# A decoder trunk on one core: the first two projection units interleaved, a copy and a square exchanged, and products over 32 rows in the pooling mixer

**Profiler page.** One profiled execution on the slowest core, in us unless ns is written; L12 is line 12 of the kernel. 1 busy time (PEld: TensorE's weight loads), 2 busy tenths in 40 slices (PEclk: granted clock), 3 DMA queues, 4 the chain that ended last, 5 costly groups with the idle time before them and its releaser, 6 DMA issues.

```text
span 1711.7 us, 20220 instructions
## 1 busy us (share of the span) xinstructions
PE 1624.6 (95%) x7870; PEld 1350.8 (79%) x7870; DVE 1522.1 (89%) x1212; ACT 1037.9 (61%) x865; POOL 440.8 (26%) x225
## 2 busy tenths in 40 slices
PE   3999999998999999999999989899999999999992
PEld 3787777887788888888888869788888888888881
DVE  5898977467899999999999988899999999999997
ACT  7521113225777777777777634587777777777762
POOL 2122222223235332222322100014523232222310
PEclk9899999998999999999999999899999999999996
DMA  9799643306999999999999875399999999999986
GB/s 353 229 351 350 238 153 114 153 37 238 408 351 384 383 385 387 387 384 379 384 391 389 324 290 224 118 341 375 386 380 390 383 387 387 379 387 388 382 314 259
DMA packets 130906, 552.89 MB, mean 323 GB/s; under 512 B 28357, under 2 KB 47329, under 8 KB 81657
## 3 DMA queue, kind: packets, MB, share of 16 engines
q1 hardware_dynamic: 97514, 503.30, 77.2%
q0 software_dynamic: 18432, 33.60, 5.2%
q10 hardware_dynamic: 14864, 14.69, 2.5%
HBM read 534.69 MB, written 50.37 MB: 342 GB/s over the span
## 4 chain that ended last, share of the span: by engine, by line
PE 89%; DVE 6%; ACT 3%; DMA 2%; issue 1%; POOL 0%; SPq 0%; DVEq 0%; ACTq 0%
PE ps L1983 13%; PE ps L1986 13%; PE ps L1990 13%; PE ps L2000 7%; PE ps L2003 7%; PE ps L2007 6%; PE ps L1825 3%; PE ps L1826 3%; PE ps L1827 3%; PE ps L1777 3%; PE ps L2033 2%; PE ps L1955 2%; PE ps L1957 1%; PE ps L2133 1%; PE ps L1956 1%; PE ps L1858 1%
## 5 line engine op out<-in xcount | busy, mean ns | idle before, releaser
L1582 DVE TENSOR_TENSOR unit_low<-unit,unit_high 128x2048 fp32r<-128x2048 f32 x384 | 856.8, 2288 | 5.1 <-ACT unit_high L1060 5.1
L1060 ACT ACTIVATE unit_high<-unit 128x2048 fp32r<-128x2048 f32 x384 | 735.5, 1915 | 60.6 <-DMA unit<-in_moe_w_up_dram 21.5
L838 POOL DMA_INDIRECT expert_rows<-y_out,assignment x64 | 224.8, 3513 | 780.4 <-DVE y_out L1611 757.3
L1983 PE MATMUL ps<-unit_high,block_columns_high 128*128 128x512 f32 x1024 | 280.6, 396 | 4.5 <-ACT block_columns_high L982 4.5
L1990 PE MATMUL ps<-unit_high,block_columns_low 128*128 128x512 f32 x1024 | 274.4, 390 | 0.7 <-DVE block_columns_low L1587 0.7
L1986 PE MATMUL ps<-unit_low,block_columns_high 128*128 128x512 f32 x1024 | 274.5, 390 | 0.1
L1986 PEld LDWEIGHTS ps<-unit_low,block_columns_high 128*128 128x128 f32 x1024 | 192.2, 188 | 41.6 <-DVE unit_low L1582 0.5
L1990 PEld LDWEIGHTS ps<-unit_high,block_columns_low 128*128 128x128 f32 x1024 | 192.1, 188 | 41.4 <-DVE block_columns_low L1587 1.2
L1983 PEld LDWEIGHTS ps<-unit_high,block_columns_high 128*128 128x128 f32 x1024 | 188.1, 189 | 40.9 <-ACT block_columns_high L982 5.4
L2000 PE MATMUL ps<-unit_high,act_columns_high 128*128 128x512 f32 x512 | 143.3, 402 | 1.8 <-ACT act_columns_high L1079 1.8
L1079 ACT ACTIVATE act_columns_high<-ps 128x512 fp32r<-128x512 f32 x64 | 38.3, 599 | 172.3 <-PE ps L2033 172.3
(11 more groups left out here) (247 smaller groups left out, 1959.9 us busy)
## 6 DMA issues: line engine op xcount, KB each, us to landing
unit<-in_moe_w_gate_dram SPq DMA_DIRECT2D x128, 1024.0 KB, 7.8
unit<-in_moe_w_up_dram SPq DMA_DIRECT2D x128, 1024.0 KB, 7.4
unit<-in_moe_w_down_dram SPq DMA_DIRECT2D x128, 1024.0 KB, 8.4
cond_w<-in_w_ada_dram SPq DMA_DIRECT2D x80, 512.0 KB, 5.9
y_in<-expert_rows SPq DMA_DIRECT2D x16, 1024.0 KB, 7.1
x_rows<-in_x_dram SPq DMA_DIRECT2D x8, 1024.0 KB, 9.8
cond_w<-in_w_ada_dram SPq DMA_DIRECT2D x8, 1024.0 KB, 11.0
in_w<-in_w_in_even_dram ACTq DMA_DIRECT2D x12, 512.0 KB, 9.5
```

Of the source, the lines that this page charges most:

```text
L838: g.indirect_dma_start(out=y_dram[l], out_offset=bass.IndirectOffsetOnAxis(ap=index, axis=0), in_=src[:, :], in_offset=None, bounds_check= ...
L1060: a.activation(high[k][:, :], raw[i % SLOTS][:, :], ACT.Copy).then_inc(unit_high, 1)
L1582: v.tensor_tensor(low[i % SLOTS][:, :], raw[i % SLOTS][:, :], high[k][:, :].bitcast(F32), ALU.subtract)\
L1983: mm(dst, xT_hi[:, q, :], high[k][:, cols], start=q == 0, stop=False)
```

**Starting point.**

| | before |
|---|---|
| median of three runs | 1717.12 us (1713.53 to 1718.37) |
| the profiled execution's own time | 1713.52 us |
| its span | 1711.7 us |
| mean granted TensorE clock | 0.979 of full |
| TensorE matmul busy | 1624.6 us (95%) |
| TensorE weight load busy | 1350.8 us (79%) |
| VectorE busy | 1522.1 us (89%) |
| ScalarE busy | 1037.9 us (61%) |
| GpSimd busy | 440.8 us (26%) |
| chain that ended last | PE 89%, DVE 6%, ACT 3%, DMA 2%, issue 1% |

**Reference program.**

```python
h = rmsnorm(x, norm_mix_g[l]) * (1 + sc_m) + sh_m
if l % 2 == 0:
    z = h @ w_in_even[i]
    u, v, b_gate, c_gate, x_in = jnp.split(z, split_pts, axis=-1)
    y_a = chunk_sgu(u, v, sgu_norm_g[i], w_spatial[i], b_spatial[i])
    y_b = short_gated_conv(b_gate, c_gate, x_in, conv_w[i])
    y = jnp.concatenate([y_a, y_b], axis=-1) @ w_out_even[i]
else:
    y = pool_mixer(h, w_pool[i], pool_scale[i])
x = x + g_m * y
h = rmsnorm(x, norm_ffn_g[l]) * (1 + sc_f) + sh_f
x = x + g_f * hier_moe(h, ...)
...
def pool_mixer(h, w_pool, pool_scale):
    csum = jnp.cumsum(hf, axis=1)
    for g, win in enumerate(POOL_WINDOWS):
        cg = csum[..., sl]
        lagged = jnp.pad(cg, ((0, 0), (win, 0), (0, 0)))[:, :s]
        pooled = (cg - lagged) / count - hf[..., sl]
        outs.append(pooled.astype(h.dtype) @ w_pool[g])
    return jnp.concatenate(outs, axis=-1) * pool_scale
```

**Modification.** Four things change. Units 0 and 1 are worked through together, unit 1 one column block behind unit 0, and five products whose result nobody reads run ahead of them; VectorE and ScalarE make the first column blocks in another order to suit it, with `piece_high(1)` and `piece_low(1)` behind the first pair of blocks. In the pooling stage ScalarE copies the first pooled columns before it squares tile 1. VectorE makes the rows of tile 1 in two halves, each with its own count of `h_ready`, and TensorE waits for each. The products with `band_prev` contract over the last 32 rows of the tile before and of the band, where it was all 128.

```diff
--- before.py
+++ after.py
@@ -358,6 +358,7 @@
         PT = ps[:, 4 * CH:6 * CH]
         ROWS = [PT, ps[:, 6 * CH:8 * CH]]
         PM = BANK[6]
+        REACH_ROWS = 32
         ORDER = [(0, 0), (1, 0), (0, 1), (1, 1)] + [(w, half) for w in range(2, PIECES) for half in range(2)]
         PL = BANK[7]
         COUNTS = PM[:, NT * NE:(NT + 1) * NE]
@@ -856,7 +857,7 @@
 
             for l in range(LAYERS):
                 if l:
-                    pool.wait_ge(h_ready, NT + 1)
+                    pool.wait_ge(h_ready, NT + 2)
                     pool.wait_ge(x_mixed1, YB + 1)
                     clear_gathered()
                 for s in range(2):
@@ -937,11 +938,11 @@
                     for k in (2 * b, 2 * b + 1):
                         a.activation(h_hi[:, k, tokens], hT[:, k, tokens], ACT.Identity, scale=a_m[:, k:k + 1],
                                      bias=mod_c[:, SH_M, k:k + 1]).then_inc(h_act, 1)
-                    if half == 0 and b == 0:
-                        piece_high(1)
                     act.wait_ge(h_act, 12 * half + 3 * b + 2)
                     a.activation(hT[:, k, tokens], hT[:, k, tokens], ACT.Identity, scale=a_m[:, k:k + 1],
                                  bias=mod_c[:, SH_M, k:k + 1]).then_inc(h_act, 1)
+                    if half == 0 and b == 0:
+                        piece_high(1)
 
             dst = (zT, ybT, yaT)
             for u, (w, half) in enumerate(ORDER):
@@ -1134,17 +1135,22 @@
                 act.dma_start(xn_dram[1][t * P:(t + 1) * P, :], xn[t % 2][:, :]).then_inc(xn_stored[t % 2], 16)
 
             for k in range(NT + 1):
-                if k < NT:
+                def squares():
                     act.wait_ge(combined, k + 1)
                     ch.link(a.activation(y_buf(0, k)[:, 1, :], xr[:, k, :], ACT.Square,
                                          accum_out=ss[:, N_MIX1, k:k + 1]))
                     root(N_MIX1, k, k + 1).then_inc(c_ss, 1)
+
+                if k < NT and k != 1:
+                    squares()
                 if 0 <= k - 1:
                     act.wait_ge(pool_T, k)
                     if k >= 2:
                         act.wait_ge(mixed1_done, k - 1)
                     a.activation(pooledT[:, :, :], PA[0].rearrange("p (k q) -> p k q", q=P), ACT.Copy)\
                      .then_inc(pool_kept, 1)
+                if k == 1:
+                    squares()
                 if 0 <= k - 2:
                     entry_squares(1, k - 2)
                     entry_columns(1, k - 2)
@@ -1226,15 +1232,12 @@
                     dve.wait_ge(h_act, 12 * half + 3 * b + 1)
                     v.tensor_scalar(hT[:, k, tokens], hT[:, k, tokens], a_m[:, k:k + 1], mod_c[:, SH_M, k:k + 1],
                                     ALU.mult, ALU.add).then_inc(h_dve, 1)
-                    if b:
-                        dve.wait_ge(h_act, 12 * half + 3 * b)
-                        h_rest(k - 1, half)
                     dve.wait_ge(h_dve, 4 * half + b + 1)
                     h_rest(k, half)
-                    if half == 0 and b == 1:
+                    dve.wait_ge(h_act, 12 * half + 3 * b + 3)
+                    h_rest(k + 1, half)
+                    if half == 0 and b == 0:
                         piece_low(1)
-                dve.wait_ge(h_act, 12 * half + 12)
-                h_rest(KD - 1, half)
 
             def quad_sum(n, i):
 
@@ -1720,7 +1723,7 @@
                     ch.link(v.reciprocal(rstd[:, N_MIX1, t:t + 1], sd[:, N_MIX1, t:t + 1]))
                     if t >= 2:
                         dve.wait_ge(pool_T, t)
-                    for cols in (slice(0, HALF), slice(HALF, D)) if t == 0 else (slice(0, D),):
+                    for cols in (slice(0, HALF), slice(HALF, D)) if t < 2 else (slice(0, D),):
                         h = h_r[t % 2][:, cols]
                         ch.link(v.scalar_tensor_tensor(out=h, in0=xr[:, t, cols], scalar=rstd[:, N_MIX1, t:t + 1],
                                                        in1=a1b[:, cols], op0=ALU.mult, op1=ALU.mult))
@@ -1810,6 +1813,29 @@
                               acc[n][:, half * CH:(half + 1) * CH], start=True, stop=True)
                 last.then_inc(part_summed, 1)
 
+            def slab(u, k):
+
+                w, half = ORDER[u]
+                tokens = slice(half * CH, (half + 1) * CH)
+                w_hi, w_lo = piece_hi[w % HRING][:, k, :], piece_lo[w % RING][:, k, :]
+                mm(BANK[u % 4], w_hi, h_hi[:, k, tokens], start=k == 0, stop=False)
+                mm(BANK[u % 4], w_hi, h_lo[:, k, tokens], start=False, stop=False)
+                return mm(BANK[u % 4], w_lo, h_hi[:, k, tokens], start=False, stop=k == KD - 1)
+
+            def first_pair():
+
+                for k in range(KD + 1):
+                    if k < KD:
+                        pe.wait_ge(h_low, k + 1)
+                        last = slab(0, k)
+                        if k == KD - 1:
+                            last.then_inc(proj_done, 1)
+                    if k == 1:
+                        pe.wait_ge(w_low, 2)
+                    if k:
+                        last = slab(1, k - 1)
+                last.then_inc(proj_done, 1)
+
             def project(u):
 
                 w, half = ORDER[u]
@@ -1817,21 +1843,21 @@
                 if u >= 4:
                     done = u - 3
                     pe.wait_ge(*((proj_kept, done) if done <= 6 * KA else (z_kept, done - 6 * KA)))
-                tokens = slice(half * CH, (half + 1) * CH)
                 for k in range(KD):
-                    if u in (0, 2):
+                    if u == 2:
                         pe.wait_ge(h_low, half * KD + k + 1)
-                    w_hi, w_lo = piece_hi[w % HRING][:, k, :], piece_lo[w % RING][:, k, :]
-                    mm(BANK[u % 4], w_hi, h_hi[:, k, tokens], start=k == 0, stop=False)
-                    mm(BANK[u % 4], w_hi, h_lo[:, k, tokens], start=False, stop=False)
-                    last = mm(BANK[u % 4], w_lo, h_hi[:, k, tokens], start=False, stop=k == KD - 1)
+                    last = slab(u, k)
                 last.then_inc(proj_done, 1)
                 if u in QUAD_BEHIND:
                     sum_quad(QUAD_BEHIND[u])
 
             pe.wait_ge(x_T_kept, NT)
             pe.wait_ge(mod_ready0, 1)
-            for u in range(2 * PIECES):
+            pe.wait_ge(w_low, 1)
+            for _ in range(5):
+                mm(BANK[2], piece_hi[0][:, 0, :], piece_hi[0][:, 0:4, :].rearrange("p k n -> p (k n)"), start=True, stop=True)
+            first_pair()
+            for u in range(2, 2 * PIECES):
                 project(u)
 
             pe.wait_ge(ws_loaded, 16)
@@ -2107,18 +2133,20 @@
             pe.wait_ge(made_ready, 2)
             pe.wait_ge(pool_scaled, 1)
             for t in range(NT):
+                if t >= 2:
+                    pe.wait_ge(h_ready, t + 3)
                 if t:
-                    pe.wait_ge(h_ready, t + 2)
                     pe.wait_ge(pool_kept, t)
                 for q in range(KD):
                     g = q // 2
-                    if t == 0 and q % (KD // 2) == 0:
-                        pe.wait_ge(h_ready, 1 + 2 * q // KD)
+                    if t < 2 and q % (KD // 2) == 0:
+                        pe.wait_ge(h_ready, 2 * t + 1 + 2 * q // KD)
                     part = PA[0][:, q * P:(q + 1) * P]
                     last = mm(part, h_r[t % 2][:, q * P:(q + 1) * P], (band if t else band0)[:, g, :],
                               start=True, stop=t == 0)
                     if t:
-                        last = mm(part[:, 0:REACH], h_r[1 - t % 2][:, q * P:(q + 1) * P], band_prev[:, g, :],
+                        last = mm(part[:, 0:REACH], h_r[1 - t % 2][P - REACH_ROWS:P, q * P:(q + 1) * P],
+                                  band_prev[P - REACH_ROWS:P, g, :],
                                   start=False, stop=True)
                 last.then_inc(pool_T, 1)
                 if t >= 2:
```

**Forecast.** TensorE was taken to bound the kernel nearly everywhere (89% of the chain of waits). 1717.1 - 1.9 (spatial products) + 0.2 (pooling) gave about 1715.4; predicted 1715.0 us, range 1709.0 to 1718.5.

**After the run.** Run time went up by 2.4%.

The changed kernel takes 1759.15 us (1755.4 to 1765.45, four runs) against 1717.57 us: slower, by a ratio of 1.0244 with a 95% interval of 1.023 to 1.0258. That is 41.6 us, and far outside the range of the prediction. The profiled execution has a span of 1753.3 us. The profiled execution of the kernel before, 1713.52 us, was the fastest of its runs, some 4 us under their median, so a difference of a few us between a stage there and the same stage elsewhere means little.

A forecast was written before the change was run, and what follows sets the result against it.

The forecast's parts named there:

- fewer rows leave the columns, so I count nothing for it: Pooling stage, reach products: each costs a 192 ns weight load for 128 columns, so fewer rows were counted as no gain.
- The rival: Pooling stage: each of 56 reach products breaks weight-load overlap by 0.13 us, 7 us in all: 1722.5; chance of slower 0.09.
- The first units: Projection start: warm-up products and paired units bring the clock up near 47; 48 products end near 56.7, before near 60.1.
- the projection would end 2.7 us earlier: End of the projection: some 2.7 us earlier, after second-half low columns take back about 0.7; little more than half survives.
- the start of the spatial products: After the projection: VectorE's first normed v, ready at 244.3, limits the start to 244.35, before 246.22: gain 1.9 us.
- The exchanged copy and square: Pooling stage: first copy 1.3 us earlier, second has its turn behind tile 2's square and root at 1013.35: 0.2 us lost.

**Why the prediction was wrong.**

**The main cause.** The kernel is 41.6 us slower because the products with `band_prev`, the reach products, contract over 32 rows, each between band products that contract over all 128: TensorE changes 56 times there and back. With the reach products put back to 128 rows, and everything else of the change kept, it took 1717.48 us, as before. Two costs add up:

- *The change itself, 0.29 us there and back at the full clock.* A band product and its reach product take 0.74 us in place of 0.45. It is the change that is paid for, and not the short product: with two and two in a block, a block took 1.18 us in place of 0.89; with all eight band products ahead of all eight reach products, a tile took 0.27 us more in place of 8 x 0.29. Over 128 rows the weight loads of one product began 0.23 us behind those of the product ahead, before these were done; across a change they began 0.42 and 0.32 us behind, after these were done. Neighbours in different PSUM banks paid the same, and so did products over 64 rows. 56 x 0.29 is 16 us. The Trainium skill, page "TensorEngine Tiling (Array Packing)", section "Key Properties", says that "Changing tiling mode (not just tile) drains the TensorE". The runs agree, if a change of row count is such a change of mode, which no trace names, and they give a price: 0.29 us there and back.
- *The clock.* In a stretch of 54 us of the pooling stage the granted clock was 1.00 before and 0.69 after, that is, at the lower level, 1.2 GHz, for more than half of it; the busy time did not show it, 52.89 of the 54 us before and 53.12 after. Router products that took 1.95 us took 3.63. The stage is 40.5 us longer than with 128 rows (144.2 against 103.7); without the 16 us of the changes, some 24 us are left to the clock, an estimate by subtraction.

**The step that failed: "fewer rows leave the columns, so I count nothing for it".** The cost of a reach product was taken from the length of its weight load, held to go by the columns, so that fewer rows were put at nothing. The premise was right: a weight load over 32 rows measured 184 ns, one over 128 rows 192. (The Trainium skill says the same, page "TensorE: Matmul & The Clock Gate", section "LDWEIGHTS (loading the stationary operand)": a load over 32 rows takes as long as one over 128; the trace agrees.) The conclusion was wrong, because the row named what one load costs by itself, and the pair's 0.45 us lives on overlap: its four weight loads of 0.19 us each fit into it only because each begins before the work ahead of it is done. What a change of rows does to that overlap stands in no row of the kernel before; measured, it costs 0.29 us a pair and brings the clock down with it, 41.6 us where nothing was counted.

**The rival had the mechanism and missed the size.** A broken overlap was named as the strongest way to a slower time, at 0.13 us for each product, 7 us in all: 1722.5 us. The direct cost is more than twice that, 0.29 us, and the clock, which was not in the rival at all, cost more than the direct part. A stretch in which TensorE had been at 1.00 was taken to stay there. The chance of slower, 0.09, was too small for a rival of which no row could say anything. (The number given, 1715.0 us, also lies 0.4 under the forecast's own sum of 1715.4; beside the miss it is nothing.)

**The first units: the mechanism right, the gain not kept.** The unread products and the interleaved pair did bring the full pace at 47.6 us, where it was still half at 51.67 before, and the two units ended at 57.66 us, forecast 56.7, before 60.12. The forecast that the projection would end 2.7 us earlier failed: it ended 0.4 us earlier. TensorE waits 1.14 us for VectorE's last condition sum, a wait that is not in the rows before; the forecast took VectorE's work as no earlier than before, and this sum came 2.2 us later. That VectorE limits the start of the spatial products, some 1.9 us earlier, held in the changed kernel's profiled execution: the first normed v was ready at 244.02 us and they started at 244.31, against 246.22 before. It did not hold with 128 rows put back, where v was ready at 244.21 but products of TensorE ran at half pace behind the wait for v_w_low: 246.09. Whether the gain is there thus hangs on the clock in one execution.

**The exchanged copy and square: the waits as forecast, the pace not.** With 128 rows put back, the second copy has its turn behind the square and its root, as forecast at a cost of 0.2 us. TensorE's wait for the first copy falls from 2.39 us to 1.11 and that for the second grows from 1.11 to 2.20, so the exchange moves a wait and takes next to nothing off. But the eight products behind the second wait took 3.44 us in place of 1.99, which the forecast did not have. The rows before:

```profile
1005.90 3.72 PE L2133 MATMUL ps<-pool_w,pooled_columns 128*128 128x256 f32 x16 [2.39 <-ACT pooled_columns L1146]
...
1014.21 1.99 PE L2133 MATMUL ps<-pool_w,pooled_columns 128*128 128x256 f32 x8 [1.11 <-ACT pooled_columns L1146]
```

The longer wait is not shown to be the cause of the half pace: before, the products behind 2.39 us ran at full pace, and in the changed kernel the eight took 3.38 us behind a wait of 1.11, where the second copy had waited for TensorE's longer pairs and not for the square. In the changed kernel and in the six tried with other rows or another order of the reach products, these eight took 3.2 us or more. In all, what the forecast counted, 1.9 us gained and 0.2 lost, comes to nothing: 1717.48 us with 128 rows put back, ratio 1.0002 (0.9991 to 1.0012). Where the 1.9 us went is shown only in part: with 128 rows put back the pooling stage began 1.7 us later than in the profiled execution before, in code ahead of it that single executions run through with differences of several us.

**What stays open.** The clock's part is measured but its cause is not settled. Beyond the 103.7 us of the stage with 128 rows and beyond 0.27 to 0.29 us for each change, the stage lost some 24 us with eight changes a tile, 9 and 12 with four (two single runs), and 14 with one, estimates by subtraction: more changes do not cost the clock in proportion. With all eight band products of a tile ahead of its eight reach products, 32 rows in place of 128 made the stage 11.8 us longer, with a clock of 0.78 for 0.87, though changes between row counts account for only 1.9 us; that speaks for the row count. But with reach products over 64 rows, alternating as in the change, the clock was nearly as low as with 32 (0.73 against 0.69), which speaks for the changes. The order plays a part too: all band products first, with 128 rows throughout, had the clock at 0.87 where alternating had 0.97. These were not separated.

**What to carry to other kernels.**

Do not shorten the contraction of a small product that stands between full ones: next to nothing is saved on its weight load, and each change there and back cost 0.29 us here. If it must be short, put such products together, but measure: that brought this stage from 144.2 to 119.4 us, still 11.8 above the same order over 128 rows. Read the granted clock of a stage beside its busy share, and look at the pace of the products behind a wait, not only at the wait. A gain of one engine ahead of a stage that another engine paces is worth only what that other engine's rows leave.

**What the runs showed of the hardware that was not expected.**

- A change of TensorE between products over 128 rows and products over 32 or 64 rows costs 0.29 us there and back (fp32, 128 columns of weights), within one bank as between two; within a run of 32-row products the pace is that of full ones, ten instructions in 1.28 us.
- The granted clock fell to 0.69 in a stretch where TensorE was shown as busy for 53.12 of 54 us. Before it fell, the engine had been changing between row counts; with all band products ahead of all reach products it fell to 0.78, with one such change in a tile.
- With 128 rows put back a wait of 2.20 us was followed by eight products at half pace (3.44 us for 1.97); in the changed kernel a wait of 2.20 us elsewhere was followed by products at full pace (0.39 us busy each), and a wait of 1.11 us by the same eight at half pace (3.38 us). The length of the wait alone did not tell.
